# Weights stored in HBM by half blocks, x and y by tiles, in a two-layer decoder trunk

### Which function is being tuned?

```python
def trunk(x, c, h0_re, h0_im, p, keep_v):
    for l in range(DEPTH):                                   # 2 layers, D = 1024
        mod = (jax.nn.silu(c) @ p['w_ada'][l] + p['b_ada'][l])[:, None, :]
        sh1, sc1, gt1, sh2, sc2, gt2 = jnp.split(mod, 6, axis=-1)
        h = rmsnorm(x, p['g_norm1'][l]) * (1.0 + sc1) + sh1
        proj = h @ p['w_in'][l]                              # -> u, v, s, gate A, gate B
        ...
        y_a = u * mixed.reshape(bsz, L, D_A)                 # causal mixing in chunks of 128
        y_b, h_last = s5_branch(ps, ...)                     # diagonal complex state space, GELU, GLU
        merged = jax.nn.sigmoid(pga) * y_a + jax.nn.sigmoid(pgb) * y_b
        x = x + gt1 * (merged @ p['w_out'][l])
        h = rmsnorm(x, p['g_norm2'][l]) * (1.0 + sc2) + sh2
        x = x + gt2 * (jnp.square(jax.nn.relu(h @ p['w_ff1'][l])) @ p['w_ff2'][l])
        ...
    y = rmsnorm(x, p['g_final'])
```

### What does the change do?

On the host each weight matrix is reordered into blocks of [128 partitions, 4096], so that the eight rows of a block that go to one partition lie next to each other; x, y and the scratch `xs` are held as [128, 8 x 2064], tile by tile, as they lie in SBUF. Each load of a half block then reads one contiguous run of 2048 elements for a partition where it read four of 512; an x tile has one run of up to 3328 elements where it had eight of 416. What is loaded, its order, its slots and its waits stay as they were.

```diff
-    xT = din("xT", [D, NT])
+    xT = din("xT", [128, 8 * NT])
...
-    w_ada = din("w_ada", [DEPTH, D, 6 * D])
-    w_in = din("w_in", [DEPTH, D, 5 * D])
+    w_ada = din("w_ada", [DEPTH, 12, 128, 4096])
+    w_in = din("w_in", [DEPTH, 10, 128, 4096])
...
-    xs_d = dscratch("xs", [D, NT], F32)
+    xs_d = dscratch("xs", [128, 8 * NT], F32)
...
-            w = wsrc(key).rearrange("(k p) n -> p k n", p=128)
+            w = wsrc(key)
             for j in range(2):
-                h.dma_start(out=wts[:, s, 4 * j:4 * j + 4, :], in_=w[:, 4 * j:4 * j + 4, :]).then_inc(w_ld[s].sem, w_ld[s].dma(key))
+                h.dma_start(out=wts[:, s, 4 * j:4 * j + 4, :].rearrange("p k n -> p (k n)"), in_=w[:, 2048 * j:2048 * j + 2048]).then_inc(
+                    w_ld[s].sem, w_ld[s].dma(key))
...
-        xT3, xs3, yT3 = (t.rearrange("(k p) n -> p k n", p=128) for t in (xT, xs_d, yT))
-
-        def cols(t3, ti):
+        def cols(t, ti):
             t0, tn = TT[ti]
-            return t3[:, :, t0:t0 + tn]
+            return t[:, 8 * t0:8 * t0 + 8 * tn]
...
-        h.dma_start(out=xt(0), in_=cols(xT3, 0)).then_inc(x_ld[0].sem, x_ld[0].dma("first"))
+        h.dma_start(out=cols(x32, 0), in_=cols(xT, 0)).then_inc(x_ld[0].sem, x_ld[0].dma("first"))
...
-                h.dma_start(out=cols(yT3, ti)[:, k0:4 * half + 4, :], in_=xt(ti)[:, k0:4 * half + 4, :]).then_inc(y_st.sem, y_st.dma((ti, half)))
+                tn = TT[ti][1]
+                share = slice(k0 * tn, (4 * half + 4) * tn)
+                h.dma_start(out=cols(yT, ti)[:, share], in_=cols(x32, ti)[:, share]).then_inc(y_st.sem, y_st.dma((ti, half)))
...
+def _half_blocks(w):
+
+    g, b = w.shape[1] // D, w.shape[2] // 512
+    a = w.reshape(DEPTH, g, 8, 128, b, 512).transpose(0, 1, 4, 3, 2, 5)
+    return np.ascontiguousarray(a.reshape(DEPTH, g * b, 128, 4096))
```

More of the change, by code:

```diff
@@ L144, in build_once @@
     tmask_d = din("tmask", [128, 128])
-    w_ada = din("w_ada", [DEPTH, D, 6 * D])
-    w_in = din("w_in", [DEPTH, D, 5 * D])
[L147 to L150, removed]
+    w_ada = din("w_ada", [DEPTH, 12, 128, 4096])
+    w_in = din("w_in", [DEPTH, 10, 128, 4096])
+    w_glu = din("w_glu", [DEPTH, 2, 128, 4096])
+    w_out = din("w_out", [DEPTH, 2, 128, 4096])
+    w_ff1 = din("w_ff1", [DEPTH, 8, 128, 4096])
+    w_ff2 = din("w_ff2", [DEPTH, 8, 128, 4096])
     lam_d = din("lam", [DEPTH, 128, 288])
@@ L161, in build_once @@
     ss_o = dout("ss_o", [DEPTH, 128, 1024])
-    yT = dout("yT", [D, NT])
+    yT = dout("yT", [128, 8 * NT])
     gv_o = dout("gv_o", [DEPTH, 16, D])
-    xs_d = dscratch("xs", [D, NT], F32)
+    xs_d = dscratch("xs", [128, 8 * NT], F32)
     ac_d = dscratch("acoef", [DEPTH, 64, 4, 64], F32)
@@ L303, in wsrc @@
         name, l, b = key
-        c = slice(512 * b, 512 * b + 512)
         if name == "ada":
-            return w_ada[l, :, c]
+            return w_ada[l, b]
         if name in ("U", "V", "S", "GA", "GB"):
-            base = {"U": 0, "V": 1024, "S": 2048, "GA": 3072, "GB": 4096}[name]
-            return w_in[l, :, base + 512 * b:base + 512 * b + 512]
+            return w_in[l, 2 * ("U", "V", "S", "GA", "GB").index(name) + b]
         if name == "GLU":
-            return w_glu[l, :, c]
+            return w_glu[l, b]
         if name == "OUT":
[L313 to L317, removed]
+            return w_out[l, b]
+        return (w_ff1 if name[:2] == "fu" else w_ff2)[l, 2 * int(name[2]) + b]
     def freed(key):
@@ L1752, in _ @@
         e.wait_ge(w_ld[1], w_ld[1].at(("S", 0, 0)))
-        h.dma_start(out=xt(1), in_=cols(xT3, 1)).then_inc(x_ld[1].sem, x_ld[1].dma("first"))
+        h.dma_start(out=cols(x32, 1), in_=cols(xT, 1)).then_inc(x_ld[1].sem, x_ld[1].dma("first"))
         e.wait_ge(w_ld[2], w_ld[2].at(("S", 0, 1)))
-        h.dma_start(out=xt(2), in_=cols(xT3, 2)).then_inc(x_ld[2].sem, x_ld[2].dma("first"))
+        h.dma_start(out=cols(x32, 2), in_=cols(xT, 2)).then_inc(x_ld[2].sem, x_ld[2].dma("first"))
         e.wait_ge(x_ld[2], x_ld[2].at("first"))
-        h.dma_start(out=xt(3), in_=cols(xT3, 3)).then_inc(x_ld[3].sem, x_ld[3].dma("first"))
+        h.dma_start(out=cols(x32, 3), in_=cols(xT, 3)).then_inc(x_ld[3].sem, x_ld[3].dma("first"))
         for i, base in ((0, 2304), (1, 0)):
@@ L1763, in _ @@
         e.wait_ge(dve_done, dve_done.at(("gw", 0, 1, 7)))
-        h.dma_start(out=xt(4), in_=cols(xT3, 4)).then_inc(x_ld[4].sem, x_ld[4].dma("first"))
+        h.dma_start(out=cols(x32, 4), in_=cols(xT, 4)).then_inc(x_ld[4].sem, x_ld[4].dma("first"))
         for l in range(DEPTH):
@@ L1787, in _ @@
             h.dma_start(out=sp_o[l], in_=chn[:]).then_inc(sp_st.sem, sp_st.dma(l))
-            src = xs3 if l else xT3
+            src = xs_d if l else xT
             e.wait_ge(mm_done, mm_done.at(("y", l, 7, 4)))
             for ti in (4, 3):
-                h.dma_start(out=xt(ti), in_=cols(src, ti)).then_inc(x_ld[ti].sem, x_ld[ti].dma(("x", l)))
+                h.dma_start(out=cols(x32, ti), in_=cols(src, ti)).then_inc(x_ld[ti].sem, x_ld[ti].dma(("x", l)))
             e.wait_ge(dve_done, dve_done.at(("GLU", l, 7, 4)))
             for ti in (2, 1, 0):
-                h.dma_start(out=xt(ti), in_=cols(src, ti)).then_inc(x_ld[ti].sem, x_ld[ti].dma(("x", l)))
+                h.dma_start(out=cols(x32, ti), in_=cols(src, ti)).then_inc(x_ld[ti].sem, x_ld[ti].dma(("x", l)))
             if l + 1 < DEPTH:
@@ L1797, in _ @@
                     e.wait_ge(dve_done, dve_done.at(("x", "fd3", l, 4) if ti == 4 else ("fd3", l, 7, ti)))
-                    h.dma_start(out=cols(xs3, ti), in_=xt(ti)).then_inc(xs_st[ti].sem, xs_st[ti].dma(l))
+                    h.dma_start(out=cols(xs_d, ti), in_=cols(x32, ti)).then_inc(xs_st[ti].sem, xs_st[ti].dma(l))
         for ti in UP:
@@ L1819, in _order, with _tiles, _untiled @@
     return (p % 16) * 8 + p // 16
+def _tiles(xT):
+    a = xT.reshape(8, 128, NT)
+    return np.concatenate([a[:, :, t0:t0 + tn].transpose(1, 0, 2).reshape(128, 8 * tn) for t0, tn in TT], axis=1)
+def _untiled(a):
+    out = np.empty((8, 128, NT), a.dtype)
+    for t0, tn in TT:
+        out[:, :, t0:t0 + tn] = a[:, 8 * t0:8 * t0 + 8 * tn].reshape(128, 8, tn).transpose(1, 0, 2)
+    return out.reshape(D, NT)
+def _half_blocks(w):
+    g, b = w.shape[1] // D, w.shape[2] // 512
+    a = w.reshape(DEPTH, g, 8, 128, b, 512).transpose(0, 1, 4, 3, 2, 5)
+    return np.ascontiguousarray(a.reshape(DEPTH, g * b, 128, 4096))
 def _host_inputs(inp):
@@ L1862, in _host_inputs @@
                   msk=msk, vecs=vecs, gfin=gfin, gvb=gvb, wsT=wsT, bsp=bsp, ident=np.eye(128, dtype=f), tmask=tmask,
-                  w_ada=g("w_ada"), w_in=g("w_in"), w_glu=g("w_glu"), w_out=g("w_out"), w_ff1=g("w_ff1"), w_ff2=g("w_ff2"))
+                  **{n: _half_blocks(g(n)) for n in ("w_ada", "w_in", "w_glu", "w_out", "w_ff1", "w_ff2")})
     maps = []
@@ L1867, in _host_inputs @@
         xs = x_sample[16 * c:16 * c + 16, 0, :]
-        xT = np.ascontiguousarray(np.concatenate([xp, xs], axis=0).T)
+        xT = np.ascontiguousarray(_tiles(np.concatenate([xp, xs], axis=0).T))
         cT = np.ascontiguousarray(np.concatenate([c_prompt[c:c + 1], c_sample[16 * c:16 * c + 16]], axis=0).T)
@@ L1886 @@
     place = np.argsort(_order())
-    y_prompt = np.stack([rs[c]["yT"][:, :2048].T.reshape(16, 128, D)[:, place].reshape(2048, D) for c in range(8)], axis=0)
-    y_sample = np.concatenate([rs[c]["yT"][:, 2048:].T for c in range(8)], axis=0)[:, None, :]
+    yT = [_untiled(rs[c]["yT"]) for c in range(8)]
+    y_prompt = np.stack([yT[c][:, :2048].T.reshape(16, 128, D)[:, place].reshape(2048, D) for c in range(8)], axis=0)
+    y_sample = np.concatenate([yT[c][:, 2048:].T for c in range(8)], axis=0)[:, None, :]
     gv = np.concatenate([rs[c]["gv_o"] for c in range(8)], axis=1)[:, :, None, :]
```

### What does the profiler show before the change?

One profiled execution on the slowest core, in us unless ns is written; L12 is line 12 of the kernel. 1 busy time (PEld: TensorE's weight loads), 2 busy tenths in 40 slices (PEclk: granted clock), 3 DMA queues, 4 the chain that ended last, 5 costly groups with the idle time before them and its releaser, 6 DMA issues.

```text
span 2069.0 us, 38117 instructions; the slowest of 8 cores (2059.3 to 2069.0 us)
## 1 busy us (share of the span) xinstructions
PE 1937.6 (94%) x13512; PEld 1068.4 (52%) x13512; DVE 1234.7 (60%) x2676; ACT 923.8 (45%) x1847; POOL 156.1 (8%) x203
## 2 busy tenths in 40 slices
PE   1678999989999999999999999998999999999996
PEld 0345455544555555555555545554455555555553
DVE  6876788851665376575553588885266424343447
ACT  3865743445456433335066574355446530302123
POOL 1001101101000110111000110100100000000000
PEclk9888999989999999999999999999999999999998
DMA  9724434424442457775346342111734132222114
GB/s 186 182 88 85 68 58 68 72 61 110 89 123 41 61 102 131 129 132 100 63 144 172 54 63 42 34 34 57 153 71 103 19 53 42 41 41 41 26 17 164
DMA packets 156458, 171.85 MB, mean 83 GB/s; under 512 B 7728, under 2 KB 151216, under 8 KB 156144
## 3 DMA queue, kind: packets, MB, share of 16 engines
q0 software_dynamic: 91728, 99.40, 30.7%
q1 hardware_dynamic: 33184, 51.76, 7.8%
q10 hardware_dynamic: 31360, 18.26, 3.4%
HBM read 225.32 MB, written 32.96 MB: 125 GB/s over the span
## 4 chain that ended last, share of the span: by engine, by line
PE 82%; DVE 7%; DMA 4%; issue 4%; ACT 2%; DVEq 0%; POOL 0%; ACTq 0%; POOLq 0%; SPq 0%
PE ps L345 59%; PE ps L346 8%; PE ps L493 6%; PE ps L568 3%; DVE sb_arena L1253 3%; DMA sb_wts<-w_in 2%; PE ps L575 2%; PE ps L472 2%; DMA sb_wts<-w_ada 1%; PE ps L367 1%; DVE sb_bB L1253 1%; PE ps L356 1%; DVE sb_bB L1483 1%; ACT sb_arena L656 0%; PE ps L505 0%
## 5 line engine op out<-in xcount | busy, mean ns | idle before, releaser
L345 PE MATMUL ps<-sb_hb,sb_wts 128*128 128x416 bf16 (+3 forms) x4480 | 903.6, 342 | 33.6 <-DVE sb_bA L1341 13.5
L345 PEld LDWEIGHTS ps<-sb_hb,sb_wts 128*128 128x128 bf16 x4480 | 432.5, 99 | 385.6 <-issue 53.2
L1315 DVE SCALAR_TENSOR_TENSOR sb_x<-ps,sb_mod,sb_x 128x416 f32<-128x416 f32 (+1 forms) x400 | 248.2, 642 | 161.8 <-PE ps L346 161.0
L345 PE MATMUL ps<-sb_bA,sb_wts 128*128 128x416 bf16 (+1 forms) x1680 | 332.3, 338 | 1.3 <-ACT sb_bA L1140 1.3
L345 PE MATMUL ps<-sb_bB,sb_wts 128*128 128x416 bf16 (+1 forms) x1680 | 332.3, 338 | 0.0
L1026 ACT ACTIVATE sb_tb<-ps 128x416 bf16<-128x416 f32 (+1 forms) x320 | 157.5, 515 | 339.8 <-PE ps L346 321.9
L345 PEld LDWEIGHTS ps<-sb_bA,sb_wts 128*128 128x128 bf16 x1680 | 164.0, 98 | 129.5 <-issue 1.5
L345 PEld LDWEIGHTS ps<-sb_bB,sb_wts 128*128 128x128 bf16 x1680 | 164.2, 98 | 128.6 <-issue 0.3
L346 PE MATMUL ps<-sb_hb,sb_wts 128*128 128x416 bf16 (+3 forms) x640 | 218.1, 341 | 0.0
L991 ACT ACTIVATE sb_hb<-sb_x 128x416 bf16<-128x416 f32 (+1 forms) x200 | 96.3, 538 | 169.0 <-DVE sb_x L1315 152.6
L1253 DVE TENSOR_TENSOR sb_arena<-sb_arena,sb_s5c 128x1024 f32<-128x1024 f32 (+2 forms) x152 | 150.3, 997 | 15.1 <-DVE sb_arena L1253 0.9
(11 more groups left out here) (156 smaller groups left out, 1774.9 us busy)
## 6 DMA issues: line engine op xcount, KB each, us to landing
sb_wts<-w_ff POOLq DMA_DIRECT2D x64, 512.0 KB, 8.1
sb_wts<-w_ada POOLq DMA_DIRECT2D x48, 512.0 KB, 9.9
sb_wts<-w_in POOLq DMA_DIRECT2D x40, 512.0 KB, 11.2
sb_x<-xT SPq DMA_DIRECT2D x8, 1664.0 KB, 18.3
sb_wts<-tctab POOLq DMA_DIRECT2D x16, 640.0 KB, 4.2
xs<-sb_x SPq DMA_DIRECT2D x4, 1664.0 KB, 6.3
sb_x<-xs SPq DMA_DIRECT2D x4, 1664.0 KB, 20.7
yT<-sb_x SPq DMA_DIRECT2D x4, 1664.0 KB, 6.5
```

Of the source, the lines that this page charges most:

```text
L345: h.matmul(bank[:, 0:tn], lhsT=wts[:, s, k, 128 * mm:128 * mm + 128], rhs=bufk(src, k, t0, tn), start=(k == 0), stop=False)
L1315: done(h.scalar_tensor_tensor(out=x[:, m, 0:hc], in0=p[:, 0:hc], scalar=mod[:, gate + m, 0:1], in1=x[:, m, 0:hc], op0=ALU.mult, op1=ALU.ad ...
```

### How long did it take before?

| what | value |
|---|---|
| time, median of 3 (lowest to highest) | 2073.8 us (2072.63 to 2075.27) |
| profiled execution | 2070.55 us, span 2069.0 us on core 1 |
| spans of the eight cores | 2059.3 to 2069.0 us |
| busy: PE, DVE, ACT | 1937.6 (94%), 1234.7 (60%), 923.8 us (45%) |
| DMA packets | 156458, of which 151216 under 2 KB |
| queue q0 (weights, issued by GpSimd) | 91728 packets, 99.40 MB, 30.7% of 16 engines' span |
| queue q1 | 33184 packets, 51.76 MB, 7.8% |
| queue q10 | 31360 packets, 18.26 MB, 3.4% |
| store of y, 800 KB, issue to landing | 6.4 us (median of 2) |
| HBM read, written | 225.32 MB, 32.96 MB |

### What happened to the run time?

Change in run time: +0.85%.

The kernel with the change takes 2091.8 us (median) against 2073.2 us before, measured side by side: the ratio is 1.0085, with a 95% interval of 1.0071 to 1.0099, so it is about 17.6 us slower. Some executions of all these kernels fall into a slower state, with a lower granted clock on one or both dies; ratios, and the medians of the experiments, are of the executions outside it, and for the change that median is 2090.5 us. The profiled execution took 2093.18 us, its span is 2091.6 us on core 7, and the spans of the eight cores run from 2072.7 to 2091.6 us.

A forecast was written before the change was run, and what follows sets the result against it. The prediction took VectorE's S5 table building to pace the first 157 us, not the weights. Savings of 3 us at VectorE's waits, 2 at GB and 1 at y, together 6 to 7 off 2073.8, gave 2067 us (2058 to 2074.5).

The forecast's parts named there:

- VectorE and not the weights paces the first 157 us: Before the state products at 157 us: VectorE's S5 table building sets the pace; earlier weights mostly make TensorE wait longer.
- I count 3 us saved: First 160 us: part of VectorE's 4.4 and 2.5 us of waits going back to x and the weights, 3 us saved.
- The way to the other side: Longer weight packets delay small coefficient and table transfers feeding VectorE: 5 us more, against 3 us saved, about 2076 us.
- Later weights arrive ahead of their use and give nothing: Weight loads after the early ones: already there before they are needed, so faster transfers save no time.
- 10 to 20% off a transfer: Weight and x transfers: longer HBM reads per packet shorten each by 10 to 20%, estimated from the queue lines.
- the wait for the second GB block: In the chain, with TensorE idle: a wait of 11.4 us was to shrink by 2 us.
- the last store of y: End of the kernel: this store, 6.4 us to landing, was to take 1 us less.

### Why was the prediction wrong?

The prediction was 2067 us, in a range of 2058 to 2074.5 us; 2091.8 us was measured. The main cause is the length of the weight packets: each now reads 8 KB and takes 390 ns instead of 111 ns, and beside them the small transfers that feed VectorE's building of the S5 tables (the tables of the state recurrence) land late. With the weights in the same blocks and only the runs cut back to 2 KB, the kernel took 2070.8 us, a ratio to before of 0.9990 (0.9979 to 1.0001). A lower clock is not the cause: in the executions of the change, the core spans with a mean granted clock of 0.977 or more have a median of 2084.0 us, the others 2078.0 us.

- **That VectorE and not the weights paces the first 157 us** was right. TensorE began on the fourth block of `w_ada` at 44.4 us instead of 50.7 us, and the state products still started later, by 9 us from slowest core to slowest core and by 11.3 us as an average of the eight, because VectorE stood still.
- **"I count 3 us saved" at VectorE's waits** is the step that failed. The prediction looked at the waits that faster loads could shorten (4.4 and 2.5 us, which fell to 4.0 and 0.9 us) and did not ask which transfers VectorE depends on without waiting for them yet. The coefficients of the state recurrence make a round trip through HBM, a store of four times 16 KB and a load of eight times 128 KB. Before, they came back just in time, and no core waited more than 0.8 us. With 8 KB packets the median store took 17.4 us instead of 6.9 us, VectorE waited 10.1 us, and the state products started at 166.0 us instead of 157.1 us. In place of 3 us saved, the runs showed 9 to 11 us lost there.
- **The way to the other side**, that longer weight packets hold back the small transfers of coefficients and tables, named this mechanism, at 5 us and about 2076 us. It was mis-sized, with two places to cover: 9 to 11 us of delay at the start, and a second loss of about 7 us where the tables of layer 1 are built beside the feed-forward of layer 0. There ScalarE's and VectorE's waits for table transfers grew (VectorE's for the table `Bic` from 4.2 to 9.4 us) and TensorE lost 7.6 us of 200. With short runs for the first nine blocks alone the kernel was still 0.24% slower than before (0.12 to 0.36%); with short runs in the feed-forward of layer 0 as well, the ratio was 0.9993 (0.9983 to 1.0003).
- **"Later weights arrive ahead of their use and give nothing"** was right for the weights, and left out that their transfers run beside others that are waited for.
- **"10 to 20% off a transfer"** held for the packet time (30.7% of the span down to 27.1%, so 12% less), though it does not follow from the lines that it cites: 11 of 111 ns, saved on three packets of four, is 7%. Loads landed sooner by different amounts: those of `w_ada` in 8.5 us instead of 9.9 us, of `w_in` in 10.2 instead of 11.2 us, of the feed-forward weights in 7.8 instead of 8.1 us. The error lay in what this was worth.
- **That the wait for the second GB block (weights of the second gate) loses 2 us** failed: it is 11.9 us, after 11.4 us.
- **That the last store of y loses 1 us** was right: SyncE's wait for the stores of y at the end fell from 6.0 to 4.6 us.

The size of the effect follows the packet. With weight packets of 113, 202 and 390 ns (runs of 2, 4 and 8 KB) the coefficient store took 6.2, 10.0 and 17.4 us. The Trainium skill, "DMA: Bandwidth & Descriptors", section "Queues, rings and completion order", says that each DMA engine goes round its queues and takes a whole packet from one before it turns to the next. By that rule a transfer of few bytes in many packets pays for the length of its neighbour's packets, and these three points agree with it in direction; no run here shows the turns themselves. On the page a packet holds several descriptors, while the trace lists each run of a partition by itself, so the two counts of packets are not the same. That the small transfers wait at the DMA engines, and not elsewhere on their way, is argued and not shown.

Taken as an average of the eight cores, the two losses make up the whole: 11.3 us at the start of the state products of layer 0, and 7.4 us from there to those of layer 1, against 17.6 us in the time of the slowest core. With short runs for the first nine blocks alone the first was gone (state products at 155.2 us, 155.7 us before) and 4.2 us of the second were left.

One thing stays open. With the third weight block held back until the coefficient store had landed, 8 KB runs kept, the state products started at 158.4 us on the slowest core, which bears out the role of that store, yet the kernel took 2098.3 us. Two of its cores had a granted clock of 0.81 from 190 to 290 us while TensorE was busy without a gap, and why was not tested; the spans of the six others were about 7 us shorter on average than with the change.

### What carries over to other kernels?

A larger transfer run is not free for the others: list the small transfers that run beside it, and ask of each who needs it and with how little time to spare, also where the profile before shows no wait. Go by the slowest of them: here the median landing of a table store fell while the longest rose, and the longest was waited for. Lengthen the runs of a bulk stream where it is waited for and where nothing small that matters runs beside it; here no such place gained, and runs of 8 KB outside the table building changed nothing (0.9993). A gain in the busy share of a queue says little until a wait at the end of a chain depends on it.

### What did the runs show of the hardware?

- Four times the bytes in a weight packet took three and a half times its time (390 against 111 ns), so the weight queue gained only 12%; the median landing of a load of 512 KB written gained between 4% (feed-forward weights, 8.1 to 7.8 us) and 14% (`w_ada`, 9.9 to 8.5 us).
- A store of 16 KB took 6.2, 10.0 or 17.4 us (medians) as the runs of another queue were 2, 4 or 8 KB long, although its own packets were the same.
- The weights' place in HBM, as strided rows of 2 KB or as contiguous megabytes read in the same runs of 2 KB, made no measurable difference to the time: 2069.6 and 2070.8 us, ratios of 0.9989 and 0.9990, both with x by tiles.
- With the third block held, cores 2 and 3 of the profiled execution had a granted clock of 0.81 from 190 to 290 us, while cores 0 and 1 of the same die had 1.00 from 200 to 260 us. On core 2, 136 matmuls took 35.82 us where they took 29.46 us before. 0.81 lies between the half and the full clock.
